# Spectra stage in another order; filter sizes of both directions summed by TensorE; tables loaded from GpSimd's queue

**Profile.** How to read it: one execution, slowest core, us unless ns; L and a number is a source line. 1 busy time by engine, 2 the same in 40 slices (tenths; PEclk the granted TensorE clock), 3 DMA queues, 4 the chain that set the end, 5 groups by cost and what they waited for, 6 DMA issues and landing times. The chain is left out here.

```text
span 2884.5 us, 43696 instructions
## 1 busy us (share of the span) xinstructions
PE 2776.0 (96%) x18007; PEld 2455.5 (85%) x18007; DVE 1977.9 (69%) x1922; ACT 1486.2 (52%) x1425; POOL 76.1 (3%) x65
## 2 busy tenths in 40 slices
PE   7999999999999999999998999999999899999999
PEld 6799998788888888888884788999999788999898
DVE  6655575688888888888886766666555565565554
ACT  3444454476777776777773336444433236444442
POOL 1000000000000000000002100000000100000000
PEclk8999999899999999999997999999999999999999
DMA  6255540899999999999996343443455343443452
GB/s 195 74 176 191 190 147 31 324 395 372 367 379 355 385 363 377 371 359 380 363 367 229 110 124 110 147 146 132 134 189 190 110 134 103 157 141 125 146 190 103
DMA packets 370695, 640.42 MB, mean 222 GB/s; under 512 B 15112, under 2 KB 201574, under 8 KB 369268
## 3 DMA queue, kind: packets, MB, share of 16 engines
q1 hardware_dynamic: 367848, 628.55, 62.6%
q10 hardware_dynamic: 1550, 5.57, 0.5%
q0 software_dynamic: 1152, 4.19, 0.4%
HBM read 618.74 MB, written 19.53 MB: 221 GB/s over the span
## 5 line engine op out<-in xcount | busy, mean ns | idle before, releaser
L377 DVE TENSOR_TENSOR slots_low<-slots,w_hi_low 128x2048 fp32r<-128x2048 f32 x240 | 549.9, 2294 | 382.8 <-ACT w_hi_low L366 382.4
L366 ACT ACTIVATE w_hi_low<-slots 128x2048 fp32r<-128x2048 f32 x240 | 452.6, 1890 | 329.2 <-PE ps L960 174.2
L1307 DVE TENSOR_TENSOR slots_low<-slots,w_hi_low 128x2048 fp32r<-128x2048 f32 x224 | 503.4, 2287 | 66.3 <-ACT w_hi_low L1261 66.3
L479 PE MATMUL ps<-x_hi_low,w_hi_low 128*128 128x256 f32 x1520 | 435.3, 286 | 31.9 <-DVE x_lo_low L564 16.9
L479 PE MATMUL ps<-x_hi_low,slots_low 128*128 128x256 f32 x1520 | 428.7, 282 | 0.0
L479 PE MATMUL ps<-x_lo_low,w_hi_low 128*128 128x256 f32 x1520 | 428.6, 282 | 0.0
L1261 ACT ACTIVATE w_hi_low<-slots 128x2048 fp32r<-128x2048 f32 x224 | 416.6, 1908 | 14.4 <-DMA slots<-in_moe_w_up_dram 10.9
L1204 PE MATMUL ps<-slots_low,x_hi_low 128*128 128x512 f32 x896 | 353.3, 394 | 0.0
L479 PEld LDWEIGHTS ps<-x_hi_low,w_hi_low 128*128 128x128 f32 x1520 | 292.3, 192 | 38.9 <-issue 31.9
L479 PEld LDWEIGHTS ps<-x_lo_low,w_hi_low 128*128 128x128 f32 x1520 | 291.7, 192 | 0.3
L479 PEld LDWEIGHTS ps<-x_hi_low,slots_low 128*128 128x128 f32 x1520 | 291.9, 192 | 0.0
(11 more groups left out here) (524 smaller groups left out, 5199.6 us busy)
## 6 DMA issues: line engine op xcount, KB each, us to landing
slots<-in_moe_w_gate_dram SPq DMA_DIRECT2D x112, 1024.0 KB, 5.3
slots<-in_moe_w_up_dram SPq DMA_DIRECT2D x112, 1024.0 KB, 6.0
slots<-in_moe_w_down_dram SPq DMA_DIRECT2D x112, 1024.0 KB, 5.4
slots<-in_mlp_w_dram SPq DMA_DIRECT2D x64, 1024.0 KB, 5.3
slots<-in_w_in_dram SPq DMA_DIRECT2D x54, 1024.0 KB, 5.3
slots<-in_ffn_w_gate_dram SPq DMA_DIRECT2D x14, 1024.0 KB, 5.0
slots<-in_ffn_w_up_dram SPq DMA_DIRECT2D x14, 1024.0 KB, 5.0
slots<-in_ffn_w_down_dram SPq DMA_DIRECT2D x14, 1024.0 KB, 4.9
```

Of the source, the lines that this page charges most:

```text
L366: act.activation(w_hi[:, s.buffer, 0:s.kt * s.cols], slots[:, s.slot, 0:s.kt * s.cols], ACT.Copy).then_inc(w_hi_done, 1)
L377: dve.tensor_tensor(slots_low[:, s.slot, 0:n], slots[:, s.slot, 0:n], w_hi[:, s.buffer, 0:n].bitcast(F32), ALU.subtract).then_inc(w_lo_don ...
L479: mm = pe.matmul(b[:, t * T:(t + 1) * T], w, xx[:, k, :], **flags)
L1307: dve.tensor_tensor(low[i % NS], raw[i % NS], his[i % R].bitcast(F32), ALU.subtract).then_inc(lo_done, 1)
```

**Starting point.**

| profiled execution | |
|---|---|
| its time, its span | 2886.27 us, 2884.5 us |
| TensorE busy | 2776.0 us, 96% |
| VectorE busy | 1977.9 us, 69% |
| ScalarE busy | 1486.2 us, 52% |
| GpSimd busy | 76.1 us, 3% |
| DMA, mean over the span | 222 GB/s |
| experts' stage, from its first product to its last | about 539 to 1526 us |
| spectra stage | 1530 to 1597 us |

**Computes.**

```python
def moe_swiglu(h, router, wg, wu, wd):
    ...
    for e in range(N_EXPERTS):
        y = y + combine[..., e:e + 1] * swiglu(h, wg[e], wu[e], wd[e]).astype(jnp.float32)
    return y.astype(h.dtype)
```

**Change tried.** It does seven things.

1. `load_tables` is issued by GpSimd at the start of the expert stage, behind the scatters, and no longer by SyncE at its end. The rows of the memory go with it, into halves of `x_lo` and `x_hi` that the experts don't use.
2. The last store of y is issued by ScalarE, not by SyncE.
3. TensorE issues 16 empty products behind the last pass.
4. The addition of the two directions on GpSimd goes; `add_up` sums both, with 16 products for 8.
5. The turned rows are added behind filter 1, not filter 2, and the squares, the mean and its reciprocal are taken in filter 2, not behind filter 3.
6. `sized` stands ahead of the rows' join; the split of a slab goes from filter 1 to filters 2 and 3.
7. The spectrum `F` has a buffer of its own.

```diff
@@ experts
-                    load_tables(sp)
                     for s in range(AHEAD):
                         sp.wait_ge(used, SLABS * n + s + 1)
                         fetch(sp, after + s)
-                    sp.wait_ge(act_out, n + 1)
-                    sp.wait_ge(dve_out, n + 1)
-                    sp.dma_start(block_of_rows(y_rows, n), y[:, :]).then_inc(last_stored, 16)
...
                     pool.memset(h2[64:65, :, :], 1.0)
+                    load_tables(pool)
...
                     n = passes(pe, body, pass_count(pe))
+                    keep_busy(pe, 8, MISC)
...
                     empty(n)
+                    act.wait_ge(act_out, n + 1)
+                    act.wait_ge(dve_out, n + 1)
+                    act.dma_start(block_of_rows(y_rows, n), y[:, :]).then_inc(last_stored, 16)
@@ spectra, TensorE
-                            pe.wait_ge(windowed, 4 * N)
+                            pe.wait_ge(windowed, 4 * (N - 1))
...
+                                    if i == N - 1:
+                                        pe.wait_ge(returned, 2 * d + t + 1)
...
-                            pe.wait_ge(added, i + 1)
+                            pe.wait_ge(absd, 2 * i + 2)
                             pe.wait_ge(evens_out, 2 * i + 1)
                             for m in range(4):
-                                for t in range(TT):
-                                    mm = pe.matmul(bank(4)[:, m:m + 1], ab[:, 0, t, m * P:(m + 1) * P], ones[:, 0:1], start=(t == 0), stop=(t == TT - 1))
+                                for d in range(2):
+                                    for t in range(TT):
+                                        mm = pe.matmul(bank(4)[:, m:m + 1], ab[:, d, t, m * P:(m + 1) * P], ones[:, 0:1], start=(d == t == 0), stop=(d == t == 1))
...
                             add_up(i)
+                            if i == N - 3:
+                                turn_rows()
                             if i == N - 2:
-                                turn_rows()
-                        mean_squares()
+                                pe.wait_ge(windowed, 4 * N)
+                                mean_squares()
@@ spectra, VectorE
                             join(i, 1)
+                            dve.wait_ge(summed, i + 1)
+                            dve.tensor_scalar(filter_size[:, 1, 4 * i:4 * i + 4], ...).then_inc(sized, 1)
                             if i == 0:
...
-                            if i == 1:
-                                split_lo(dve, BEFORE_MOE, len(stream.slabs))
-                            dve.wait_ge(summed, i + 1)
-                            dve.tensor_scalar(filter_size[:, 1, 4 * i:4 * i + 4], ...).then_inc(sized, 1)
-                            if i == N - 2:
+                            if i == N - 3:
                                 dve.wait_ge(rows_turned, 1)
...
-                        dve.wait_ge(means_made, 1)
-                        dve.tensor_scalar(ms[:, :], bank(0)[:, 0:T], 1.0 / D, EPS, ...).then_inc(shifted, 1)
+                            if i == N - 2:
+                                dve.wait_ge(means_made, 1)
+                                dve.tensor_scalar(ms[:, :], bank(0)[:, 0:T], 1.0 / D, EPS, ...).then_inc(shifted, 1)
+                                split_lo(dve, BEFORE_MOE, len(stream.slabs))
+                                dve.wait_ge(rooted, 1)
+                                dve.reciprocal(ms[:, :], ms[:, :]).then_inc(root_inverted, 1)
+                                dve.wait_ge(root_inverted, 1)
@@ spectra, GpSimd
-                            pool.wait_ge(absd, 2 * i + 2)
-                            pool.tensor_tensor(flat(ab[:, 0]), flat(ab[:, 0]), flat(ab[:, 1]), ALU.add).then_inc(added, 1)
@@ spectra, ScalarE
+                            if i == N - 2:
+                                for h in range(2):
+                                    act.wait_ge(returned, 2 * h + 2)
+                                    act.activation(sq[:, 4 * h:4 * h + 4, :], res[:, 4 * h:4 * h + 4, :], ACT.Square).then_inc(squared, 1)
+                            if i == N - 1:
+                                split_hi(act, BEFORE_MOE, len(stream.slabs))
+                                act.wait_ge(shifted, 1)
+                                act.activation(ms[:, :], ms[:, :], ACT.Sqrt).then_inc(rooted, 1)
...
@@ tables
+            m_tm = [flat(t[:, 4:8, :]) for t in (x_lo_plain, x_hi_plain)]
...
+                    for t in range(TT):
+                        queue.dma_start(m_tm[t], A["mem_2"][0][t * P:(t + 1) * P, :]).then_inc(memory_in, 16)
```

More of the change, by code:

```diff
@@ L1384, in sine_layers, with spectra @@
             return {("act", 0): tables, ("pe", 0): first, ("dve", 1): angle(0), ("act", 2): sine(0), ("pe", 2): second, ("dve", 3): angle(1), ("act", 4): store}
-        def spectra(h2, w3s, window_, first_dft, tiles, back, m_tm, early, late):
+        def spectra(h2, w3s, window_, first_dft, tiles, back, m_tm, spectrum, early, late):
             gain = gain_of("final_norm", 0)
@@ L1399, in spectra @@
                 sq = x_hi_plain
-                with stage("made", "windowed", "lag0", "mixed", "absd", "added", "summed", "sized", "inverted", "transformed", "evens_out", "joined",
+                with stage("made", "windowed", "lag0", "mixed", "absd", "summed", "sized", "inverted", "transformed", "evens_out", "joined",
                            "weighed", "rows_joined", "rows_turned", "returned", "squared", "means_made", "shifted", "rooted", "root_inverted", "scaled", "memory_turned", "memory_act_out", "memory_dve_out") as \
-                        (block, made, windowed, lag0, mixed, absd, added, summed, sized, inverted, transformed, evens_out, joined,
+                        (block, made, windowed, lag0, mixed, absd, summed, sized, inverted, transformed, evens_out, joined,
                          weighed, rows_joined, rows_turned, returned, squared, means_made, shifted, rooted, root_inverted, scaled, memory_turned, memory_act_out, memory_dve_out):
@@ L1422, in turn_memory @@
                         def turn_memory():
-                            pe.wait_ge(memory_in, 16)
+                            pe.wait_ge(memory_in, 16 * TT)
                             for g in range(KD // 2):
@@ L1501, in join @@
                         def join(i, s):
-                            if s == 0:
-                                if i:
-                                    dve.wait_ge(spectra_out, 16 * i)
-                                else:
-                                    dve.wait_ge(memory_turned, KD // 2)
+                            if s == 0 and i:
+                                dve.wait_ge(spectra_out, 16 * i)
                             dve.wait_ge(evens_out, 2 * i + s + 1)
@@ L2799, in _, with load_tables @@
                             copy_out(1)
[L2800 to L2802 removed]
+                def load_tables(queue):
+                    queue.wait_ge(hidden_out, 16)
+                    queue.dma_start(flat(h2[0:64, :, :]), hidden_dram).then_inc(spectra_in, 16)
                     for l in range(2):
[L2804 to L2807 removed]
+                        queue.dma_start(w3s[l][0:64, :], A["hy_w3_2"][l]).then_inc(spectra_in, 16)
+                        queue.dma_start(w3s[l][64:65, :], A["hy_b3_2"][l].rearrange("(a n) -> a n", a=1)).then_inc(spectra_in, 16)
+                    queue.dma_start(window[:, :], A["c_hy_window"]).then_inc(spectra_in, 16)
+                    queue.dma_start(first_dft[:, :], A["c_dft"]).then_inc(spectra_in, 16)
+                    for t in range(TT):
+                        queue.dma_start(m_tm[t], A["mem_2"][0][t * P:(t + 1) * P, :]).then_inc(memory_in, 16)
                 by_row = [A[n][0].rearrange("e (k p) n -> p e k n", p=P) for n in ("moe_w_gate", "moe_w_up", "moe_w_down")]
@@ L2819, in program @@
             ms = sb(c, "mean_square", [P, T])
-            m_tm = sb(c, "m_tm", [P, TT, D])
+            F = sb(c, "spectra", [P, 4, 512])
             assert nc.sbuf_base <= SBUF_TOP - below
@@ L2838, in program @@
                 fetch(sp, i)
-            spectra(h2, w3s, window, first_dft, (fb, pq, ab, ms), back, m_tm, early, (tables_in, 16 * loads))
+            spectra(h2, w3s, window, first_dft, (fb, pq, ab, ms), back, m_tm, F, early, (tables_in, 16 * loads))
         for l in range(2):
```

26 lines of the change are left out of this document (4 added, 22 removed).

**Outcome.** About level: a run takes 0.29% more time than it did.

Over 13 runs of each the changed kernel took 2899.7 us (median; 2889.3 to 2911.8) where the kernel before took 2892.5 (2885.5 to 2901.7). The ratio is 1.0029, 95% interval 1.0016 to 1.0041: slower. The forecast was 2896, a ratio of 1.0026 to the three runs it started from.

What follows compares the result with a forecast made beforehand. TensorE, busy 96% of the span, was taken as the bound, with saturated DMA engines setting the pace at the experts' start. 2886.3 + 8.3 (late slabs) + 0.9 (spectra stage) = 2895.5, so 2896 us; range 2883 to 2904.

Steps and rivals of the forecast that it cites:

- Slabs late at the experts' start, 8.3 us: Experts' start: nine early loads meet full DMA engines, so the slabs behind them land 8.3 us later.
- the stated end of 11 us: Experts' start: upper end of the slab loss, 11 us, with TensorE starved long enough to lose its clock again.
- 3.29 MB at 396 GB/s: Experts' start: bytes of the nine early loads divided by the measured saturated DMA rate, giving 8.3 us.
- Rival 2: Experts' start: tables absorbed, served mostly past 630 us; stall 0 to 2 us, time 2887 to 2889; chance 0.12.
- The announced sign: Experts' start: ScalarE's waits for slabs in 545 to 600 us grow by about 8 us.
- The border: Experts' end: last expert product to gather 5 to 6 us, not 11; to the spectra stage 2.5 us, clock 1.00.
- The stage if the clock held, 50.2 us from the zeroed lag: Spectra stage: at full clock VectorE ends 50.2 us after the first filter's zeroed lag, at 1584.8, against 1596.6 before.
- The clock: Spectra stage: doubled sums bring three falls, about 4.2 us each, 12.7 together; stage ends 0.9 us later than before.
- rival 4: Spectra stage: clock falls at all four sums, closing empty products low too; stage ends at 1605, kernel 2903; chance 0.11.
- The sum: Whole kernel: 2886.3 + 8.3 (late slabs) + 0.9 (spectra stage) = 2895.5, given as 2896.
- Rivals 1 to 3: Rival 1: clock holds in the spectra stage, 2882.8; chance 0.24 including falls at half price. Rival 2, rival 3: own lines.
- rival 3: Experts' start and spectra stage: tables absorbed and clock held, both together; 2874.5 to 2878, faster; chance 0.11.

Runs made afterwards that it cites:

- the two others with the same loads: Changed kernel with the addition of the two directions back on GpSimd, ratio 0.9987; changed kernel with sums against 128 columns of ones, ratio 0.9989.
- the early 2.24 MB: Kernel before with load_tables on GpSimd's queue at the experts' start, without the memory rows; ratio 1.0014.
- the 1.2 MB: Changed kernel with only hidden rows, tables and bias rows early, the other loads behind the fourth pass; one run, 2900.1 us.
- the 2.1 MB: Changed kernel with only window, transform and memory rows early, the other loads behind the fourth pass; one run, 2894.4 us.
- the version that has no fall: Changed kernel with its sums taken against 128 columns of ones instead of one; ratio 0.9989.
- wide sums and late tables: Changed kernel with sums against 128 columns, ratio 0.9989; with the nine loads held back to the fifth pass, 0.9981; with both, 0.9961.

**Why the prediction was right.**

The total was right, and so, in kind, was each place where time was to be lost or won. Part of the nearness is luck: one term was too small and one, over all executions, too large.

- *Slabs late at the experts' start, 8.3 us*: right in place, mis-sized. The profiled execution lost 8.8 us, the two others with the same loads 11.4 and 13.4, both beyond the stated end of 11 us, which was for a TensorE starved long enough to lose its clock; that happened in all three. The step "3.29 MB at 396 GB/s" leaves out that the loads bring the rate itself down. From 12 to 24 us behind the first scatter the changed kernel moved 293 GB/s; against 396 that is 1.24 MB less, or 3.1 us. My estimate from these rows is 8.3 + 3.1 = 11.4 us; the mean of the three is 11.2. The same sum gives 9.1 for the early 2.24 MB (284 GB/s; measured 9.2), 6.7 for the 1.2 MB (273 GB/s; 7.9) and 5.3 for the 2.1 MB (400 GB/s, no dip; 4.7). Rival 2 is out: all nine loads had landed by 582.2 us, none behind 630. The announced sign was that ScalarE waits about 8 us longer for slabs in 545 to 600 us; it waited 5.1 us longer (18.1 for 13.0).
- *The border*: right in kind, a little too cautious. It is 2.1 us to the stage for 2.5, and the gather starts 4.1 us behind the last product for 5 to 6, since the store's issue took 0.41 us for the 1.4 taken and the store landed in 2.9 us, less than the 3.9 taken as the lower end. The credit for it belongs to the tables' place, and hardly to ScalarE's queue, as the kernel before with early tables shows.
- *The stage if the clock held, 50.2 us from the zeroed lag*: right, 49.0 to VectorE's last work in the version that has no fall.
- *The clock*: right in kind. The forecast had three falls; the profiled execution has four (rival 4's picture), four others with the same spectra code and a warm start have two or three. The price was a little high: a microsecond at the lower level costs 0.46 to 0.49 us, a fall 3.7 in the profiled execution (15.0 us for four), where 4.2 was taken. Three falls at 4.2 make 12.7, four at 3.7 make 15.0, and the five stages lie 9.5 to 15.0 us above the one without a fall.
- *The sum*: from the last product to the end of the stage the profiled execution took 0.7 us more than before (forecast 0.9), but the mean of the five is 2.0 us less than before. With 11.2 us at the experts' start that makes 9.2 us slower, as forecast; the ratio of the runs says 8.4. That the two mis-sizings cancel is luck.
- *Rivals 1 to 3*: wide sums and late tables show each as a possible kernel, not as this one. With tables absorbed the experts end nearly as before (987.2), and with the clock held the stage is 15 us shorter than the changed kernel's; both together give 0.9961, which is rival 3 (2874.5 to 2878 forecast, 2880.6 measured on a chip where the kernel before took 2891.2).
- *What rests on the page*: the Trainium skill, "TensorE: Matmul & The Clock Gate", section "What's actually happening", has the gate follow how busy TensorE is. The first of the stretches at the sums above (3.61 of 3.61 us busy at 1.00, then 0.51) speaks against it again: busy in one-column products, then low. The wide sums, as busy and as long, kept the level, so what differs isn't busy time. Of the other page, "DMA: Bandwidth & Descriptors", section "Queues, rings and completion order" of the Trainium skill, the rule that the rings with work are served in turn, packet by packet, agrees with the trace: 205 packets of GpSimd's loads beside 209 of slabs in 6 us, and 423 beside 427. That the total rate falls with the one set of loads and not with the other doesn't follow from it.

**What to carry to other kernels.**

Before a load is moved to an idle queue, look whether the DMA engines are saturated where it lands, and not only who issues it: nine loads on an idle engine cost 9 to 13 us at a stage's start and about 1 us four passes later. Count packets too: beside 2 KB packets a queue with larger ones takes more than half of the bytes. Products of one column took as long here as those of 128 (3.63 and 3.73 us) and let the clock fall behind two sums in three; where many follow one another, make them wider; where TensorE also stands still between them, as in the old order, that alone gains nothing. Two losses can hide a gain of the same size: the new order was worth 9 to 14 us in the stage as soon as the sums cost fewer falls or none. And where the clock's falls change from one execution to the next, read them from several profiles of the same code before pricing them.

**What the runs showed of the hardware.**

- Loads from GpSimd's queue to 64 partitions beside a saturated stream of slabs lowered the rate of all transfers from about 400 to 213 to 252 GB/s for some 8 us, the DMA engines' share staying at 0.99 to 1.05, and a slab's packet took 145 ns for 84; loads to 128 partitions left the rate at 400. Whether the partitions are the reason is open.
- With work on both queues GpSimd's loads and the slabs got equal numbers of packets (205 and 209, 423 and 427 in 6 us), whatever their size, so the slabs fell from 389 GB/s to 69 and to 142.
- Sums of 32 one-column passes, started at full clock, were followed within 2 us or interrupted by clock 0.50 in 16 of 24 cases, sums of 16 such passes in 5 of 12; the same with 128 columns in none of 20.
- At stages' borders 1.7 and 1.8 us of standing still were followed by clock 0.50 at 2.4 and 1.7 us into the next work; with 16 empty products in between and then 0.3 us of standing still it held.
- One 512 KB store was issued in 2.64 us and let its reader start 10.0 us behind the start of that issue with nine loads and six slabs ahead of it on SyncE's queue, in 0.37 and 3.4 us with the six slabs alone, and in 0.41 and 3.1 us from ScalarE's queue; from there it took 6.5 us while nine loads and six slabs stood on SyncE's.
